# Hybrid encoder on eight cores: order of the stores, of the convolution and of the value banks in the first attention

### Which function is being tuned?

```python
def layer(x, mem_k, mem_v, cache_k, cache_v, conv_state, ...):
    u = rms_norm(x, attn_norm_g) @ w_in
    q, k, v, cb, cc, cx, mq = jnp.split(u, SPLIT_IDX, axis=-1)
    q = rms_norm(q...);  k = rms_norm(k...)
    a = window_attention(q, k, v, sinks)           # softmax with a learned sink in the denominator
    cy, new_conv = causal_conv(cc * cx, conv_state, conv_w)   # three taps
    cy = cb * cy
    mo = memory_attention(rms_norm(mq...), mem_k, mem_v)
    mix = concatenate([rms_norm(a), rms_norm(cy), rms_norm(mo)])
    h = x + mix @ w_out
    gate, up = split(rms_norm(h) @ w_gate_up)
    return h + (silu(gate) * up) @ w_down, new_k, new_v, new_conv

# the prompt's memory keys and values are computed per layer and are outputs too
mk, mv = split(rms_norm(mem) @ w_mem_kv);  mk = rms_norm(mk)
```

### Which lines change?

It does three things, all in the first step alone. SyncE issues the stores of the first layer's memory keys and values ahead of the four loads of the second group's x, and a wait for a weight tile ahead of those loads is dropped. VectorE does parts 0 to 3 of the first convolution (borders, the taps of either half, tails) among the steps of the first input projection, and only parts 4 and 5 behind it. The value products of odd items go to bank 0, those of even items stay in bank 3; the sums of squares of the convolution move from bank 3 ahead of the first value products to bank 0 behind them, and on ScalarE the first exponentials come ahead of the convolution's square and its reciprocal root behind the second exponentials.

```diff
+        def value_bank(s, k):
+            return 0 if s == 0 and k % 2 else 3
...
             def values(s, k):
...
-                u = 3
+                u = value_bank(s, k)
...
+                def conv_sums(u):
+                    w.wait_ge(*v_sqs.at(s, "conv"))
+                    bank(u)
+                    sums(u, ones256, sqs[0], *mm_ns.mark(s, "conv"))
+                    free[u] = a_ln.at(s, "conv")
+
                 scores(s, 0)
                 fill(FILL[0])
-                w.wait_ge(*v_sqs.at(s, "conv"))
-                bank(3)
-                sums(3, ones256, sqs[0], *mm_ns.mark(s, "conv"))
-                free[3] = a_ln.at(s, "conv")
+                if s:
+                    conv_sums(3)
                 fill(FILL[1])
                 for k in range(NI):
                     if k + 1 < NI:
                         scores(s, k + 1)
                     values(s, k)
+                    if s == 0 and k == 0:
+                        conv_sums(0)
...
             def attention(s):
                 more = s < LAST
+                if s == 0:
+                    exps(s, 0)
                 w.wait_ge(*v_cb.at(s, "cb1"))
                 w.wait_ge(*v_sqs.at(s - 1, "h"))
                 square(sq[1][:], yb[:], s, "conv")
-                exps(s, 0)
-                w.wait_ge(*mm_ns.at(s, "conv"))
-                rsqrt(3, (s, "conv"), v_mx.at(s, "conv", 1))
+                if s:
+                    exps(s, 0)
+                    w.wait_ge(*mm_ns.at(s, "conv"))
+                    rsqrt(3, (s, "conv"), v_mx.at(s, "conv", 1))
                 for k in range(NI):
                     if k + 1 < NI:
                         exps(s, k + 1)
+                    if s == 0 and k == 0:
+                        w.wait_ge(*mm_ns.at(s, "conv"))
+                        rsqrt(0, (s, "conv"), v_mx.at(s, "conv", 1))
...
                     elif name == "cb0":
                         hscale(s - 1, 7, 8)
+                    if s == 0 and name in (".q3", "k", ".k", ".m0"):
+                        convolution(0, (".q3", "k", ".k", ".m0").index(name))
...
             inputs(0)
-            for part in range(6):
+            for part in (4, 5):
                 convolution(0, part)
...
             e.dma_start(out=cv[:], in_=cv_in).then_inc(*ld_cv.mark())
-            w.wait_ge(*ld_w[8 % NW].at(8))
+            memory_out(0)
             for i in range(4):
                 load_x(1, i)
-            memory_out(0)
             heads_out(0)
```

More of the change, by code:

```diff
@@ L286, in place_of, with raw_values @@
             return a_f[lo, :, TP:T] if item == "ws" else a_f[lo, :, 128 * int(item[1]):128 * int(item[1]) + 128]
-        def raw_values(k, h):
+        def raw_values(s, k, h):
             item = ITEMS[k]
             n = {"ms": 128, "ws": 256}.get(item, 512)
-            v = ps[3][64 * h:64 * h + 64, 512 * h:512 * h + n]
+            v = ps[value_bank(s, k)][64 * h:64 * h + 64, 512 * h:512 * h + n]
             if item == "ms":
@@ L775, in weigh @@
                         w.wait_ge(*mm_pv.at(s, k, h))
-                        m = e.activation(out=d[64 * h:64 * h + 64, 0:n], in_=ps[3][64 - 64 * h:128 - 64 * h, 512 * h:512 * h + n],
+                        m = e.activation(out=d[64 * h:64 * h + 64, 0:n], in_=ps[value_bank(s, k)][64 - 64 * h:128 - 64 * h, 512 * h:512 * h + n],
                                          func=AF.Ln)
@@ L780, in weigh @@
                         w.wait_ge(*mm_pv.at(s, k, h))
-                        m = e.activation(out=place_of(k, h), in_=raw_values(k, h), func=AF.Copy)
+                        m = e.activation(out=place_of(k, h), in_=raw_values(s, k, h), func=AF.Copy)
                     m.then_inc(*a_lift.mark(s, k))
@@ L1098, in denominators @@
                     m = e.tensor_tensor(out=den[k % 2][64 * h:64 * h + 64, 0:n].rearrange("p (a q) -> p a q", a=4),
-                                        in0=ps[3][64 - 64 * h:128 - 64 * h, 512 * h:512 * h + n].rearrange("p (a q) -> p a q", a=4),
+                                        in0=ps[value_bank(s, k)][64 - 64 * h:128 - 64 * h, 512 * h:512 * h + n].rearrange("p (a q) -> p a q", a=4),
                                         in1=esink[64 * h:64 * h + 64, 4 * l:4 * l + 4].unsqueeze(2).to_broadcast([64, 4, n // 4]), op=ALU.add)
@@ L1106, in lift @@
                     w.wait_ge(*mm_pv.at(s, k, h))
-                    m = e.tensor_copy(out=place_of(k, h), in_=raw_values(k, h))
+                    m = e.tensor_copy(out=place_of(k, h), in_=raw_values(s, k, h))
                 m.then_inc(*v_lift.mark(s, k))
```

### What does the profiler show before the change?

One profiled execution on the slowest core, in us unless ns is written; L12 is line 12 of the kernel. 1 busy time (PEld: TensorE's weight loads), 2 busy tenths in 40 slices (PEclk: granted clock), 3 DMA queues, 4 the chain that ended last, 5 costly groups with the idle time before them and its releaser, 6 DMA issues.

```text
span 3113.7 us, 65057 instructions; the slowest of 8 cores (3110.0 to 3113.7 us)
## 1 busy us (share of the span) xinstructions
PE 3031.5 (97%) x24640; PEld 2318.7 (74%) x24640; DVE 1473.5 (47%) x2558; ACT 1392.0 (45%) x2072; POOL 495.7 (16%) x908
## 2 busy tenths in 40 slices
PE   5699999999999999999999999999999999999999
PEld 3377777777777777777777777777777777777777
DVE  4535626355362653626445263553626446263431
ACT  5635436264461645526354362644516354262520
POOL 1011212112121111212111121111212112121111
PEclk9699999999999999999999999999999999999999
DMA  9386978869688796988969788696977969788786
GB/s 193 62 137 96 163 113 133 137 104 162 105 141 130 113 159 100 150 137 158 165 125 172 111 135 135 107 145 106 145 125 119 145 98 151 112 132 141 123 139 117
DMA packets 163308, 407.57 MB, mean 131 GB/s; under 512 B 48192, under 2 KB 56768, under 8 KB 163008
## 3 DMA queue, kind: packets, MB, share of 16 engines
q0 software_dynamic: 142464, 378.59, 77.2%
q1 hardware_dynamic: 20544, 24.82, 2.9%
HBM read 768.73 MB, written 14.20 MB: 251 GB/s over the span
## 4 chain that ended last, share of the span: by engine, by line
PE 94%; ACT 2%; DMA 2%; issue 1%; DVE 1%; SPq 0%; ACTq 0%; DVEq 0%; POOLq 0%
PE ps L333 65%; PE ps L518 21%; PE ps L502 2%; PE ps L343 2%; PE ps L374 1%; PE ps L492 1%; PE ps L431 1%; ACT pT L763 1%; DMA o_mv<-den 1%; DMA w<-WA 1%; PE ps L457 1%; ACT L763 0%; PE ps L475 0%; DVE mx L910 0%; DMA x<-xT 0%
## 5 line engine op out<-in xcount | busy, mean ns | idle before, releaser
L333 PE MATMUL ps<-mx,w 128*128 128x288 bf16 x13312 | 1648.9, 287 | 8.1 <-DVE mx L910 3.9
L333 PEld LDWEIGHTS ps<-mx,w 128*128 128x128 bf16 x13312 | 1303.0, 98 | 347.4 <-issue 15.7
L1300 DVE TENSOR_TENSOR act<-ps,rs 128x576 bf16<-128x576 f32 x352 | 266.6, 757 | 979.3 <-PE ps L333 953.4
L518 PE MATMUL ps<-act,w 128*128 128x288 bf16 x5632 | 714.8, 286 | 0.0
L856 ACT ACTIVATE rs<-ps 128x576 f32<-128x576 f32 x352 | 229.2, 651 | 1076.8 <-PE ps L333 1076.6
L518 PEld LDWEIGHTS ps<-act,w 128*128 128x128 bf16 x5632 | 548.8, 98 | 159.5 <-issue 5.8
L1352 POOL DMA_DIRECT2D w<-WA x536 | 285.0, 533 | 1733.8 <-PE ps L333 1359.2
L333 PE MATMUL ps<-xa,w 128*128 128x288 bf16 x3328 | 428.7, 287 | 1.0 <-DVE xa L910 1.0
L333 PEld LDWEIGHTS ps<-xa,w 128*128 128x128 bf16 x3328 | 324.8, 98 | 86.8 <-issue 2.3
L1352 POOL DMA_DIRECT2D w<-WD x256 | 135.3, 529 | 860.3 <-PE ps L333 433.8
L763 ACT ACTIVATE pT<-ps 128x1024 bf16<-128x1024 f32 (+1 forms) x192 | 182.4, 1002 | 31.6 <-PE ps L431 30.0
(11 more groups left out here) (127 smaller groups left out, 1799.1 us busy)
## 6 DMA issues: line engine op xcount, KB each, us to landing
w<-WA POOLq DMA_DIRECT2D x536, 512.0 KB, 7.7
w<-WD POOLq DMA_DIRECT2D x256, 352.0 KB, 4.7
x<-xT SPq DMA_DIRECT2D x16, 576.0 KB, 10.5
yT<-x SPq DMA_DIRECT2D x15, 576.0 KB, 7.4
mkcTs<-mkcT POOLq DMA_DIRECT2D x16, 128.0 KB, 10.9
vall<-mvc POOLq DMA_DIRECT2D x64, 32.0 KB, 10.0
x<-memT SPq DMA_DIRECT2D x4, 256.0 KB, 10.7
o_mk<-den SPq DMA_DIRECT2D x8, 128.0 KB, 12.9
```

Of the source, the lines that this page charges most:

```text
L333: m = e.matmul(ps[u][:, 512 * b:512 * b + H], wv[:, kc, co:co + 128], src[:, kc, H * si:H * si + H], start=kc == 0, stop=kc == 7)
L518: m = e.matmul(ps[0][:, 512 * si:512 * si + H], wv[:, k % 11, :], act[:, k, H * si:H * si + H], start=k == 0, stop=k == NJ - 1)
L1300: e.tensor_tensor(out=halves(act[:, j, :]), in0=u2(UPS[j % 2][1]), in1=halves(rs[rs_slot.get((s, "silu", j), 0)][:]), op=ALU.mult).then_in ...
```

### How long did it take before?

| | |
|---|---|
| median of three runs | 3115.57 us (3115.22 to 3115.66) |
| the profiled execution, its own time | 3115.22 us |
| span of the profiled core, and of the eight | 3113.7 us (3110.0 to 3113.7) |
| TensorE matmul, busy | 3031.5 us, 97% |
| VectorE, busy | 1473.5 us, 47% |
| ScalarE, busy | 1392.0 us, 45% |
| granted TensorE clock, mean of a core | 0.988 to 0.990 of full speed |

### What was expected?

Before the first output product the array mostly waits, last on a store, then the convolution; afterwards the array is the limit. The first logarithm comes 13.1 us sooner, with the exponentials 13.6: 3102.0 us, range 3098.0 to 3108.0.

### Faster or slower?

Run time stayed within half a per cent, down by 0.44%.

The changed kernel took 3101.99 us (median of four runs, 3101.72 to 3102.52) against 3115.61 us before (3115.22 to 3116.06): 13.6 us less, a ratio of 0.9956 with a 95% interval of 0.9944 to 0.9968. The profiled execution took 3101.72 us; its slowest core is now core 0, and the eight spans went from 3110.0 to 3113.7 us down to 3097.6 to 3100.2 us. Among the executions of the experiments further down some were slowed on four of the cores by a lower granted clock; those more than 1.5% above the fastest are left out of the medians, and the milder ones that stay in widen the intervals.

The account below looks back on a forecast made before the run.

Parts of the forecast that it names:

- The step on the store: First attention: memory stores, issued first, land at about 60 us, so the first denominators' wait, 10.59 us of it idle, vanishes.
- The step on the convolution: First convolution: taps moved into VectorE's idle time among the projection bring the square 5.95 us forward, 70.90 to 64.95.
- The step on the banks: First attention: second pair of banks adds little (later value products waited 0.5 us); first exponentials leaving give up to 1 us.
- nothing later would give time back: Behind the first attention: none of the gain is lost, as the array is the limit from the output products on.
- The strongest way to no gain: Memory stores, now against weight loads, again take 29 us, land at 77.5; only some 6 us remain, 3109.6 us.

### Why was the prediction right?

It forecast 3102.0 us, 13.6 us less than before, and the kernel took 3101.99 us.

**The main cause.** In the first attention, alone among sixteen, TensorE has no other work to fill in, so the end moves by whatever delays the first items. Ahead of the first logarithm two waits stood in series. The one that ended last was a wait for a store: the first denominators overwrite the buffer from which the first layer's memory keys and values are stored, and those stores were queued behind four loads of 576 KB, so VectorE sat idle for 10.59 us. With the stores moved ahead and nothing else the kernel took 3109.03 us against 3117.93 for the kernel before, measured with it, and the first logarithm came 15.89 us after the first scores instead of 23.01. With the stores left late but given a buffer of their own it took 3108.63 us. Behind that wait stood the convolution's taps on VectorE; taken into VectorE's idle time among the projection, they won another 6.03 us between scores and logarithm (15.89 to 9.86), but only once the store was out of the way: with the taps moved and the second pair of banks, but the stores left late, the kernel took 3118.14 us, no faster than before. Of the 13.72 us won on the traced core between scores and logarithm, 7.12 us are thus the store's, 6.03 the taps' and 0.57 the rest's.

**The step on the store** (the stores would land at about 60 us, so the wait vanishes) held: on the traced core (core 1) the stores of the values landed within 12.7 us of their issue instead of 29.5 us, by about 63 us, 5 us before they were needed. The figure of 60 was up to 3 us too early, without effect. The margin was not the same everywhere: on core 6 they took up to 18.4 us, and the denominators still waited 0.24 us longer than on core 1. By an estimate from that core's rows, a landing 1.8 us later still would have held up the logarithm: the lift ended at 70.73 us, the denominators took 1.39 us and began at 67.50.

The Trainium skill says on the page "DMA: Bandwidth & Descriptors", in the section "Queues, rings and completion order", that each of the transfer engines consumes the descriptors of one ring in order and switches between the rings of different queues in turn. This case's trace agrees: loads issued ahead on the same queue added 17 us to a store's landing (12.4 to 29.3), while weight loads from another queue went on in both.

**The step on the convolution** (the square moves 5.95 us forward) held: from the first scores to the square it was 8.48 us before (70.90 − 62.42) and 2.45 us after (64.51 − 62.06), 6.03 us less.

**The step on the banks** (they add little, the first exponentials leaving the stretch give up to 1 us) held: banks and order together were worth 0.57 us (9.86 to 9.29); no run divides the two. From the first logarithm to the output products it took 39.99 us with one pair of banks and 39.98 us with two. The traces show why: from the logarithm on ScalarE goes from item to item without idle time for over 28 us (85.43 to 113.97 us before, 71.35 to 99.89 after), the array waits for its exponentials (3.23 us for those of the third item in the changed kernel), and the second pair of banks gives ScalarE no less to do.

**The sum.** The forecast's 13.6 us were 7.14 for the wait that the store caused on ScalarE, 5.95 for the taps and 0.5 for the exponentials; on core 1 the three parts measured 7.12, 6.03 and 0.57, 13.72 us together (23.01 − 9.29), and the kernel gained 13.6. That nothing later would give time back held too. But the forecast took from one core what varies over the eight: before, scores and logarithm lay 21.99 to 25.64 us apart on different cores, as the wait for the stores took 9.6 to 13.2 us of VectorE's time on them; after, 9.29 us on all eight. Reckoned the same way, the cores would have given 12.7 to 16.35 us, and the core that was read happened to come close to the kernel's 13.6. Repeats of one kernel also scatter by 0.8 us. The parts were right to a tenth of a microsecond on that core; that the kernel's time came out to the hundredth is luck.

**The strongest way to no gain** (the stores take 29 us again, now against weight loads) did not come about; 12.4 us was measured on core 1, and 8.1 to 18.4 us over the eight cores.

### What carries over to other kernels?

Where a buffer is reused after a store, the store's landing is part of the chain of whoever overwrites it: look for idle time that a store ended, and then either issue the store ahead of bulk loads that nobody needs yet, or give it a buffer that is idle for longer; both were worth the same here. Before pricing a second improvement on the same way, ask which wait ends last: the taps were worth 6 us behind the store's removal and nothing without it. Traces of one core, lined up at an event that the change doesn't touch, divide a gain of 0.4% to the tenth of a microsecond where the intervals of run times can't; look at all cores before taking that core's figure for the kernel's.

### What did the runs show that was not expected?

A wait for a store makes the cores differ: with it they needed 21.99 to 25.64 us between the first scores and the first logarithm, without it (stores alone moved) 15.87 to 15.91 us on all eight. And what lay ahead in the same queue weighed more on a landing time than size did: stores of 128 KB took 12.4 us in one order and 29.3 us in the other, behind loads of 576 KB of which the quickest landed in 9.8 us.

The wait was also wider than it needed to be. The first item's denominators go into `den[0]`, from which only the keys are stored, yet they wait for the stores of the values in `den[1]` too. On core 1 the stores of the keys were issued from 52.1 to 53.2 us and took 27.2 to 29.7 us, so they had landed by 82.9 us at the latest; that of the values that ended the wait landed at 83.72. No run tests the narrower wait.
